# Turning the second down projection round: moving fp32r weights, parts made step by step

## The chip, the cores and the metric

The kernel runs on 8 NeuronCores of one Trainium2 chip (two dies of four cores). Time is in microseconds on the device, that of the slowest core, median of the runs. Each core computes 128 of the 1024 tokens of the output; there is no communication between cores.

## What is computed

Two transformer-like blocks one behind the other, all in float32. The change touches only the end of the second block, its gated feed-forward part and the last norm:

```python
h2 = _rmsnorm(x, norm2_g[l])
up = _dwconv_centred(h2 @ w_up[l], ffn_dw_w[l], ffn_dw_b[l])   # 1024 -> 2 x 2816, 3 taps along the tokens
gate, val = jnp.split(up, 2, axis=-1)
x = x + (jax.nn.gelu(gate, approximate=False) * val) @ w_down[l]  # 2816 -> 1024
...
return _rmsnorm(x, norm_f_g)
```

## The kernel before

Features lie on the partitions and tokens along the free dimension, in tiles of 128 features. The second block's projections work on a core's own 128 tokens (Q_N = 130 where the convolution needs a neighbour on each side).

**Weights.** They are one stream of tiles of 128x1024 float32 (512 KB). For the second block's own-token products SyncE's queue loads them in order into a ring of OWN_RING = 12 tiles, `w_own`; `load_own(m)` (L424) waits until tile m-12 is used up, which `own_freed` says. Other, earlier products of the kernel split each float32 operand in a high and a low fp32r part and add three products (L547: hi x hi, hi x lo, lo x hi); there ScalarE makes the high part of a weight tile (L1094) and GpSimd the low part (L489), once, at the very start, VectorE (L1294).

**TensorE.** `own_product` (L819) multiplies one weight tile, as eight stationary blocks of 128x128 in plain float32, by 130 moving tokens, into one of six banks of PSUM (`own_bank`: 0 to 4 and 6). The last stage has 44 such up tiles, in pairs: for each q of FT2 = 22 a gate tile 2q and a value tile 2q+1. Behind them comes the down projection (L944): for each of the KT = 8 output tiles 22 matmuls of 128x128 stationary weights by the 128 moving tokens of `up_act`, 176 in all. Each float32 matmul is two instructions in the profile. A last product with ones (L951) sums the squares.

**VectorE and ScalarE**, in this order by program, with q running over the 22 pairs. VectorE: evict tile 2q into `up_z` (L1762); `outer_taps(q-1)`, four operations (L1747, L1752); evict tile 2q+1; `gated(q-2)`, gelu(gate) x value into `up_act` (L1740). ScalarE: the two middle taps of q (L1245), which for q >= 2 wait for gated(q-2), whose buffers they overwrite; `gelu(q-1)` (L1236). All 22 tiles of `up_act` are kept.

**The end.** For each of the eight output tiles VectorE adds into `x_own` (L1773), ScalarE squares and multiplies by the gain (L1254, L1255), VectorE adds the squares (L1274). Then the root (L966, with a table load), the reciprocal (L1283), three multiplications (L378, one on GpSimd) and three stores.

Of the kernel before, what the change touches and what calls it, by code (L numbers as in the profile page):

```python
# [12 lines left out]
CORES = 8  # L13
P = 128
# [54 lines left out]
OUT_PARTS = [slice(0, 3), slice(3, 6), slice(6, KT)]  # L69
POOL_PARTS = (2,)  # L70
# [28 lines left out]
M_DOWN = M_UP + 2 * FT2  # L99
N_OWN = M_DOWN + FT2 * KT // KT  # L100
# [5 lines left out]
           ("norm1_g_2", 8), ("b_in_2", D_IN2 // P), ("norm2_g_2", 8), ("norm_f_g_2", 8), ("conv_dw_b_2", CT),  # L106
# [21 lines left out]
def two_blocks(nc, dram, out):  # L128
    ctx = ExitStack()
    with ctx:  # L130
# [140 lines left out]
        def bank_pair(n):  # L271
# [10 lines left out]
        NORM = {"mix1": 0, "mlp": 1, "final1": 2, "mix2": 3, "ffn": 4, "final2": 5}  # L282
        SQUARES = {"mix1": 0, "mlp": 1, "final1": 2, "ffn": 3, "final2": 4}
# [22 lines left out]
        own_used = sem("own_used")  # L306
# [11 lines left out]
        merged_ready, ffn_mid, ffn_conv, ffn_gelu, ffn_act = (  # L318
            sem(n) for n in ("merged_ready", "ffn_mid", "ffn_conv", "ffn_gelu", "ffn_act"))
        x_gained, y_out_ready, stored = sem("x_gained"), sems("y_out_ready", len(OUT_PARTS)), sem("stored")  # L320
# [18 lines left out]
        J_DOWN = J_UP + 2 * FT2  # L339
# [16 lines left out]
        def own_freed(m):  # L356

            if m >= M_DOWN:
                d, k = divmod((m - M_DOWN) * KT + KT - 1, FT2)
                if k < FT2 - 1:  # L360
                    whole = sum(((i * KT + KT - 1) % FT2) < FT2 - 1 for i in range(m - M_DOWN + 1))
                    return own_used, whole
                j = J_DOWN + d
            elif m >= M_UP:
                j = J_UP + m - M_UP
# [1549 lines left out]
```

## Time and profile before

| | us |
|---|---|
| median of 3 runs (1128.09 to 1257.72) | 1129.26 |
| the profiled execution | 1127.43 |
| its span on the slowest core (core 1) | 1125.2 |
| spans of all 8 cores | 1119.8 to 1125.2 |
| mean granted TensorE clock of the cores | 0.991 to 0.998 |

The profile is one execution, on its slowest core. A span is counted from the first to the last instruction; what lies around it is 1127.43 - 1125.2 = 2.2 us. In rows of the timeline an idle time in brackets is that of the engine just before the operation, with what ended it. The operation behind another on one engine often starts a little before the end that the row of the first gives.

### The profile page before, as it was taken

The numbers are of one execution on the slowest core, as the hardware profiler recorded it, in microseconds if no ns is written. First come the engines' busy times: TensorE is split into PE (matmuls) and PEld (weight loads), VectorE is DVE, ScalarE is ACT, GpSimd is POOL, SyncE is SP. The second block draws the span as 40 slices with busy tenths as digits, with TensorE's granted clock in tenths as the row PEclk, the third lists the DMA queues.
The fourth block names the chain that finished last, engine by engine and source line by source line (L and its number), as shares of the span: only waits on it lengthen the run. The fifth ranks groups of instructions, "written<-read, shape, count | busy, mean of one in ns | idle before, by whom it ended". The sixth has DMA issues, their size and how long they took to land.

```text
span 1125.2 us, 18497 instructions; the slowest of 8 cores (1119.8 to 1125.2 us)
## 1 busy us (share of the span) xinstructions
PE 1102.6 (98%) x7779; PEld 1058.1 (94%) x7779; DVE 497.5 (44%) x985; ACT 363.7 (32%) x595; POOL 327.2 (29%) x203
## 2 busy tenths in 40 slices
PE   9899999999979999999999999999999999999997
PEld 8788999989979999999999999999999888999997
DVE  5665564655785643321132113212464168445521
ACT  7333333433444332221122112212351444333311
POOL 1632232322323333343334333332432066000000
PEclk9999999999989999999999999999999999999999
DMA  8211111111104222222222222222172565499891
GB/s 275 89 43 52 38 43 52 39 57 38 57 19 149 91 69 82 75 83 87 67 83 77 76 76 75 94 75 76 38 246 92 167 208 161 155 321 296 292 300 46
DMA packets 37074, 125.49 MB, mean 112 GB/s; under 512 B 4592, under 2 KB 6128, under 8 KB 36992
## 3 DMA queue, kind: packets, MB, share of 16 engines
q1 hardware_dynamic: 36128, 123.78, 34.2%
q8 instruction: 62, 1.02, 0.4%
q10 hardware_dynamic: 864, 0.52, 0.2%
q14 instruction: 20, 0.16, 0.0%
HBM read 123.77 MB, written 0.52 MB: 110 GB/s over the span
## 4 chain that ended last, share of the span: by engine, by line
PE 93%; DVE 2%; ACT 1%; DMA 1%; issue 1%; SPq 1%; POOL 1%; DVEq 0%; POOLq 0%; ACTq 0%
PE psum L547 64%; PE psum L819 15%; PE psum L944 3%; PE psum L665 2%; DMA w_raw<-in_weights 1%; PE psum L878 1%; PE psum L721 1%; PE psum L554 1%; PE psum L850 1%; PE psum L683 1%; PE psum L734 1%; POOL w_lo L489 1%; PE psum L735 1%; PE psum L742 0%; PE psum L863 0%
## 5 line engine op out<-in xcount | busy, mean ns | idle before, releaser
L489 POOL TENSOR_TENSOR w_lo<-w_raw,w_hi 128x1024 fp32r<-128x1024 f32 x105 | 257.7, 2456 | 342.2 <-ACT w_hi L1094 334.9
L1094 ACT ACTIVATE w_hi<-w_raw 128x1024 fp32r<-128x1024 f32 x77 | 80.9, 1050 | 149.4 <-PE psum L547 146.7
L547 PE MATMUL psum<-up_hi,w_hi 128*128 128x304 f32 x512 | 114.2, 304 | 0.0
L547 PE MATMUL psum<-act_hi,w_hi 128*128 128x304 f32 x512 | 114.0, 304 | 0.0
L547 PE MATMUL psum<-act_lo,w_hi 128*128 128x304 f32 x512 | 113.9, 304 | 0.0
L547 PE MATMUL psum<-up_lo,w_hi 128*128 128x304 f32 x512 | 113.9, 304 | 0.0
L547 PE MATMUL psum<-act_hi,w_lo 128*128 128x304 f32 x512 | 112.6, 301 | 0.0
L547 PE MATMUL psum<-up_hi,w_lo 128*128 128x304 f32 x512 | 112.6, 301 | 0.0
L1507 DVE TENSOR_TENSOR x_t<-x_t,psum 128x608 f32<-128x608 f32 x40 | 31.3, 784 | 179.1 <-PE psum L547 179.1
L547 PE MATMUL psum<-h_hi,w_hi 128*128 128x304 f32 (+2 forms) x384 | 104.9, 355 | 3.3 <-POOL w_lo L489 2.8
L547 PE MATMUL psum<-h_lo,w_hi 128*128 128x304 f32 (+2 forms) x384 | 101.1, 345 | 0.0
L547 PE MATMUL psum<-h_hi,w_lo 128*128 128x304 f32 (+2 forms) x384 | 100.7, 344 | 0.0
L484 POOL CAST w_hi<-w_raw 128x1024 fp32r<-128x1024 f32 x27 | 29.6, 1097 | 206.5 <-PE psum L547 187.8
L1555 DVE TENSOR_TENSOR act_z<-psum,rinv 128x608 f32<-128x608 f32 x32 | 25.3, 791 | 145.1 <-PE psum L547 140.4
L547 PEld LDWEIGHTS psum<-up_lo,w_hi 128*128 128x128 f32 x512 | 84.6, 189 | 0.0
L547 PEld LDWEIGHTS psum<-act_lo,w_hi 128*128 128x128 f32 x512 | 84.6, 189 | 0.0
L547 PEld LDWEIGHTS psum<-up_hi,w_lo 128*128 128x128 f32 x512 | 84.1, 188 | 0.0
L547 PEld LDWEIGHTS psum<-act_hi,w_lo 128*128 128x128 f32 x512 | 84.1, 188 | 0.0
L547 PEld LDWEIGHTS psum<-up_hi,w_hi 128*128 128x128 f32 x512 | 83.6, 188 | 0.1
L547 PEld LDWEIGHTS psum<-act_hi,w_hi 128*128 128x128 f32 x512 | 83.6, 188 | 0.0
L819 PE MATMUL psum<-h,w_own 128*128 128x130 f32 x704 | 79.1, 274 | 0.0
L819 PEld LDWEIGHTS psum<-h,w_own 128*128 128x128 f32 x704 | 78.9, 190 | 0.0
(248 smaller groups left out, 1902.2 us busy)
## 6 DMA issues: line engine op xcount, KB each, us to landing
w_own<-in_weights SPq DMA_DIRECT2D x110, 512.0 KB, 5.6
w_raw<-in_weights SPq DMA_DIRECT2D x106, 512.0 KB, 3.9
x_in<-in_x_seq SPq DMA_DIRECT2D x8, 512.0 KB, 11.9
x_t<-in_x_seq SPq DMA_DIRECT2D x8, 304.0 KB, 6.6
bias<-in_bias SPq DMA_DIRECT2D x8, 304.0 KB, 4.2
pool_inv<-in_pool_inv SPq DMA_DIRECT2D x1, 608.0 KB, 15.1
pair_mask<-in_pair_mask ACTq DMA_DIRECT2D x1, 255.0 KB, 2.9
cols<-in_cols SPq DMA_DIRECT2D x1, 198.0 KB, 13.3
```

The lines of the kernel that those rows point to most:

```text
L484: pool.tensor_copy(hi, raw).then_inc(weight_hi, 1)
L489: pool.tensor_tensor(lo, raw, hi.bitcast(F32), ALU.subtract).then_inc(weight_split, 1)
L547: last = pe.matmul(psum[:, bank + t, 0:width], w, a[:, k, first + t * width:first + (t + 1) * width], start=(k == order[0] and j == 0), st ...
L554: last = pe.transpose(psum[:, bank + c // 4, c % 4 * P:(c % 4 + 1) * P], tile, ident[:, :])
L665: last = pe.matmul(psum[:, bank, tokens], left_t[:, l % 2, pair_of, :], right_t[:, l % 2, tokens], start=True, stop=True)
L683: last = pe.matmul(psum[:, bank, place * FIRST_W:(place + 1) * FIRST_W], k_t[:, c * CHUNK:(c + 1) * CHUNK], q_pair[:, c, :], start=True, s ...
L721: last = pe.matmul(psum[:, 4 + c // 4, c % 4 * P:(c % 4 + 1) * P], kd_tok[:, c, :], v_tok[:, c, :], start=True, stop=True)
L819: last = pe.matmul(psum[:, bank, 0:tokens], w_own[:, m % OWN_RING, k * P:(k + 1) * P], rhs[i], start=i == 0, stop=i == len(part) - 1)
L944: last = pe.matmul(psum[:, bank, 0:OWN], w_own[:, (M_DOWN + m) % OWN_RING, part * P:(part + 1) * P], up_act[:, k, :], start=k == 0, stop=k ...
L1094: act.activation(w_hi[:, n % SPLIT, :], w_raw[:, n % RAW, :], ACT.Copy).then_inc(act_weight_hi, 1)
L1507: dve.tensor_tensor(halves(x_t[:, d, 0:WIN]), halves(x_t[:, d, 0:WIN]), pair(bank), ALU.add)\
L1555: dve.tensor_tensor(halves(z), pair(bank), halves(rinv[:, :]), ALU.mult).then_inc(pair_read[bank // 2], 1)
```

## The change

The down projection is turned round. The stationary operand is now the activation tile of 128 features x 128 tokens, and the weights move: 128 rows of `w_down` by 512 output features, so that the tokens come to lie on the partitions of two banks of PSUM (5 and 6), which all 22 steps add to. Both operands are split in a high and a low fp32r part, and each down tile takes six matmuls (`down_product`). The high parts are made on ScalarE (`split_down`, `split_act`) and the low parts on VectorE (`down_weight_lo`, `ffn_lo_part`), inside the loop over q: the weight parts one step behind the pair, the activation parts three, the products four (DOWN_LAG). The split weights have four buffers, the activations' parts four, `up_act` two in place of 22. The down tiles come in the stream between the up tiles, in the order of `FFN_STREAM`; their place in the ring is free once both parts are made. `x_own` is put into the two banks by eight products with the identity behind the fourth up tile. The own-token banks from the branch stage on are five in place of six. The last norm works along the free dimension: two Squares that sum as they go, one addition, root and reciprocal of one column, two multiplications with the gain row, which is loaded on its own (512 KB), and two stores. GpSimd no longer has a part in the end.

```diff
-M_DOWN = M_UP + 2 * FT2
-N_OWN = M_DOWN + FT2 * KT // KT
+DOWN_LAG = 4
+FFN_ORDER = []
+for _q in range(FT2 + DOWN_LAG):
+    FFN_ORDER += [("up", 2 * _q), ("up", 2 * _q + 1)] if _q < FT2 else []
+    FFN_ORDER += [("down", _q - DOWN_LAG)] if _q >= DOWN_LAG else []
+N_OWN = M_UP + len(FFN_ORDER)
+DOWN_SPLIT, ACT_RING = 4, 4
+SPLIT_LAG = 1
+FFN_STREAM = []
+for _q in range(FT2 + SPLIT_LAG):
+    FFN_STREAM += [("up", 2 * _q), ("up", 2 * _q + 1)] if _q < FT2 else []
+    FFN_STREAM += [("down", _q - SPLIT_LAG)] if _q >= SPLIT_LAG else []
 RAW, SPLIT, OWN_RING = 3, 3, 12
...
-        (h2, up_act), end = row(A_X, ("h2", [P, KT, Q_N]), ("up_act", [P, FT2, OWN]))
+        (h2, up_act), end = row(A_X, ("h2", [P, KT, Q_N]), ("up_act", [P, 2, OWN]))
+        ffn_hi = at("ffn_hi", [P, ACT_RING, OWN], end, F32R)
+        ffn_lo = at("ffn_lo", [P, ACT_RING, OWN], end + ACT_RING * OWN * 4, F32R)
+        (final_sq, sum_2, rinv_tok), end = row(
+            end + 2 * ACT_RING * OWN * 4, ("final_sq", [P, 2, BANK]), ("sum_2", [P, 2]), ("rinv_tok", [P, 1]))
         assert end <= A_H
-        (up_gate, up_val, up_z, y_out), _ = row(A_REST, ("up_gate", [P, 2, OWN]), ("up_val", [P, 2, OWN]), ("up_z", [P, 4, Q_N]), ("y_out", [P, KT, OWN]))
+        down_hi = at("down_hi", [P, DOWN_SPLIT, D], A_H, F32R)
+        down_lo = at("down_lo", [P, DOWN_SPLIT, D], A_H + DOWN_SPLIT * 4 * KB, F32R)
+        (up_gate, up_val, up_z), end = row(A_REST, ("up_gate", [P, 2, OWN]), ("up_val", [P, 2, OWN]), ("up_z", [P, 4, Q_N]))
+        y_out = at("y_out", [P, D], end)
+        (gain_row,), end = row(A_H + 2 * DOWN_SPLIT * 4 * KB, ("gain_row", [P, D]))
+        assert end <= A_ACT
...
-            bank = (0, 1, 2, 3, 4, 6)[(j - M_BRANCH) % 6]
-            return bank, (j - M_BRANCH) // 6 + len(range(bank, M_BRANCH, 3)) * (bank < 3)
+            bank = (j - M_BRANCH) % 5
+            return bank, (j - M_BRANCH) // 5 + len(range(bank, M_BRANCH, 3)) * (bank < 3)
...
+            if m >= M_UP:
+                kind, i = FFN_STREAM[m - M_UP]
+                if kind == "down":
+                    return down_split, i + 1
+                j = J_UP + i
...
+                if m == M_UP + 8:
+                    sp.wait_ge(merged_ready, KT)
+                    sp.dma_start(gain_row[:, :], dram["gain_row"][:, :]).then_inc(gain_row_loaded, 16)
...
+            def down_product(k):
+                pe.wait_ge(ffn_split, k + 1)
+                pe.wait_ge(down_split, k + 1)
+                a_hi, a_lo = ffn_hi[:, k % ACT_RING, :], ffn_lo[:, k % ACT_RING, :]
+                for half in range(2):
+                    features = slice(half * BANK, (half + 1) * BANK)
+                    wh, wl = down_hi[:, k % DOWN_SPLIT, features], down_lo[:, k % DOWN_SPLIT, features]
+                    for j, (a, w) in enumerate(((a_hi, wh), (a_lo, wh), (a_hi, wl))):
+                        last = pe.matmul(psum[:, 5 + half, :], a, w, start=False, stop=k == FT2 - 1 and j == 2)
+                    if k == FT2 - 1:
+                        last.then_inc(down_half, 1)
+                if k < FT2 - 1:
+                    last.then_inc(down_used, 1)
+            for kind, i in FFN_ORDER:
+                if kind == "down":
+                    down_product(i)
+                    continue
+                own_product(J_UP + i, M_UP + FFN_STREAM.index((kind, i)), [h2[:, k, :] for k in range(KT)], Q_N, ready=h_ready["ffn"] if i == 0 else None)
                 if i == 1:
                     pe.wait_ge(sq_added, (SQUARES["ffn"] + 1) * (KT - 1))
                     pe.matmul(psum[:, 7, 0:Q_N], ones[:, :], sq2_sum[:, :], start=True, stop=True).then_inc(sq_total, 1)
-            for d in range(KT):
-                bank = own_begin(J_DOWN + d)
-                for k in range(FT2):
-                    m, part = divmod(d * FT2 + k, KT)
-                    if part == 0 or k == 0:
-                        own_arrived(M_DOWN + m)
-                    if d == 0:
-                        pe.wait_ge(ffn_act, k + 1)
-                    last = pe.matmul(psum[:, bank, 0:OWN], w_own[:, (M_DOWN + m) % OWN_RING, part * P:(part + 1) * P],
-                                     up_act[:, k, :], start=k == 0, stop=k == FT2 - 1)
-                    if part == KT - 1:
-                        if k < FT2 - 1:
-                            last.then_inc(own_used, 1)
-                last.then_inc(bank_done[bank], 1)
-            pe.wait_ge(sq_added, (SQUARES["final2"] + 1) * (KT - 1))
-            pe.matmul(psum[:, 7, 0:OWN], ones[:, :], sq2_sum[:, 0:OWN], start=True, stop=True)\
-              .then_inc(sq_total, 1)
+                if i == 3:
+                    for d in range(KT):
+                        pe.matmul(psum[:, 5 + d // 4, d % 4 * P:(d % 4 + 1) * P], x_own[:, d, HALO:HALO + OWN], ident[:, :],
+                                  start=d % 4 == 0, stop=False)
...
+            def split_down(k):
+                m = M_UP + FFN_STREAM.index(("down", k))
+                act.wait_ge(own_loaded[m % OWN_RING], 16 * (m // OWN_RING + 1))
+                if k >= DOWN_SPLIT:
+                    act.wait_ge(down_used, k - DOWN_SPLIT + 1)
+                act.activation(down_hi[:, k % DOWN_SPLIT, :], w_own[:, m % OWN_RING, :], ACT.Copy).then_inc(down_hi_ready, 1)
+            def split_act(k):
+                act.wait_ge(ffn_act, k + 1)
+                if k >= ACT_RING:
+                    act.wait_ge(down_used, k - ACT_RING + 1)
+                act.activation(ffn_hi[:, k % ACT_RING, :], up_act[:, k % 2, :], ACT.Copy).then_inc(ffn_hi_ready, 1)
             for q in range(FT2):
                 for part, buf in enumerate((up_gate, up_val)):
                     i, k = 2 * q + part, part * FT2 + q
@@ -1246,15 +1275,23 @@
                                    scale=col("ffn_dw_w_2", 2 * FT2 + k), bias=col("ffn_dw_b_2", k)).then_inc(ffn_mid, 1)
                 if q:
                     gelu(q - 1)
+                if q >= 3:
+                    split_act(q - 3)
+                if q:
+                    split_down(q - 1)
+            split_act(FT2 - 3)
+            split_down(FT2 - 1)
             gelu(FT2 - 1)
-            for d in range(KT):
-                act.wait_ge(*taken(J_DOWN + d))
-                act.activation(sq2[:, d, 0:OWN], x_own[:, d, HALO:HALO + OWN], ACT.Square).then_inc(sq_ready, 1)
-                act.activation(y_out[:, d, :], x_own[:, d, HALO:HALO + OWN], ACT.Copy, scale=col("norm_f_g_2", d))\
-                   .then_inc(x_gained, 1)
-            short_root("final2", rinv2[:, 0:OWN], psum[:, 7, 0:OWN], eps2)
+            split_act(FT2 - 2)
+            split_act(FT2 - 1)
+            act.activation(rinv_tok[:, :], ones[:, 0:1], ACT.Sqrt)
+            for half in range(2):
+                act.wait_ge(down_half, half + 1)
+                act.activation(final_sq[:, half, :], psum[:, 5 + half, :], ACT.Square, accum_out=sum_2[:, half:half + 1])\
+                   .then_inc(half_squared, 1)
+            act.wait_ge(mean_added, 1)
+            act.activation(rinv_tok[:, :], sum_2[:, 0:1], ACT.Sqrt, scale=1.0 / D, bias=eps2[:, :]).then_inc(tok_root, 1)
             store(act, 1)
...
-                dve.tensor_tensor(up_act[:, q, :], up_gate[:, q % 2, :], up_val[:, q % 2, :], ALU.mult).then_inc(ffn_act, 1)
+                if q >= 2:
+                    dve.wait_ge(ffn_split, q - 1)
+                dve.tensor_tensor(up_act[:, q % 2, :], up_gate[:, q % 2, :], up_val[:, q % 2, :], ALU.mult).then_inc(ffn_act, 1)
+            def ffn_lo_part(k):
+                dve.wait_ge(ffn_hi_ready, k + 1)
+                dve.tensor_tensor(ffn_lo[:, k % ACT_RING, :], up_act[:, k % 2, :], ffn_hi[:, k % ACT_RING, :].bitcast(F32), ALU.subtract)\
+                   .then_inc(ffn_split, 1)
+            def down_weight_lo(k):
+                m = M_UP + FFN_STREAM.index(("down", k))
+                dve.wait_ge(down_hi_ready, k + 1)
+                dve.tensor_tensor(down_lo[:, k % DOWN_SPLIT, :], w_own[:, m % OWN_RING, :], down_hi[:, k % DOWN_SPLIT, :].bitcast(F32),
+                                  ALU.subtract).then_inc(down_split, 1)
...
+                    ffn_lo_part(q - 3)
+                if q:
+                    down_weight_lo(q - 1)
             outer_taps(FT2 - 1)
             gated(FT2 - 2)
+            ffn_lo_part(FT2 - 3)
             gated(FT2 - 1)
-            for d in range(KT):
-                bank = own_done(J_DOWN + d)
-                x_d = x_own[:, d, HALO:HALO + OWN]
-                dve.tensor_tensor(x_d, x_d, psum[:, bank, 0:OWN], ALU.add).then_inc(bank_read[bank], 1)
-                if d >= 2:
-                    add_square("final2", d - 1, sq2_sum[:, 0:OWN], lambda e: sq2[:, e, 0:OWN])
-            add_square("final2", KT - 1, sq2_sum[:, 0:OWN], lambda e: sq2[:, e, 0:OWN])
-            invert_root("final2", rinv2[:, 0:OWN])
-            for i, part in enumerate(OUT_PARTS):
-                if i in POOL_PARTS:
-                    continue
-                dve.wait_ge(x_gained, part.stop)
-                scale_out(dve, part).then_inc(y_out_ready[i], 1)
+            ffn_lo_part(FT2 - 2)
+            down_weight_lo(FT2 - 1)
+            ffn_lo_part(FT2 - 1)
+            dve.wait_ge(half_squared, 2)
+            dve.tensor_tensor(sum_2[:, 0:1], sum_2[:, 0:1], sum_2[:, 1:2], ALU.add).then_inc(mean_added, 1)
+            dve.wait_ge(tok_root, 1)
+            dve.reciprocal(rinv_tok[:, :], rinv_tok[:, :]).then_inc(tok_inverse, 1)
+            dve.wait_ge(tok_inverse, 1)
+            dve.wait_ge(gain_row_loaded, 16)
+            for half in range(2):
+                features = slice(half * BANK, (half + 1) * BANK)
+                dve.scalar_tensor_tensor(y_out[:, features], psum[:, 5 + half, :], rinv_tok[:, 0:1], gain_row[:, features],
+                                         ALU.mult, ALU.mult).then_inc(y_out_ready[half], 1)
```

## Rows read from the trace of the kernel before

**Rows 1.** The page, part 1: busy time, share of the span, instructions

```profile
PE 1102.6 (98%) x7779; PEld 1058.1 (94%) x7779; DVE 497.5 (44%) x985; ACT 363.7 (32%) x595; POOL 327.2 (29%) x203
```

**Rows 2.** Chain that ended last, 1000 to 1126: start, length, what

```profile
1002.77 75.18 PE psum L819 x672
1077.95 39.32 PE psum L944 x352
```

**Rows 3.** Timeline, one step: start, length, engine, operation

```profile
1071.04 0.28 DVE L1740 TENSOR_TENSOR up_act<-up_gate,up_val 128x128 f32<-128x128 f32 x1
1071.41 0.49 ACT L1245 ACTIVATE up_gate<-up_z,cols 128x128 f32<-128x128 f32 x1 [2.50 <-DVE up_act L1740]
...
1072.20 0.29 ACT L1236 ACTIVATE up_gate<-up_gate 128x128 f32<-128x128 f32 x1
1072.62 0.29 DVE L1762 TENSOR_TENSOR up_z<-psum,ln_inv 128x130 f32<-128x130 f32 x1 [1.30 <-PE psum L819]
1072.83 0.34 DVE L1747 SCALAR_TENSOR_TENSOR up_gate<-up_z,cols,up_gate 128x128 f32<-128x128 f32 x1
...
1073.61 0.34 DVE L1752 SCALAR_TENSOR_TENSOR up_val<-up_z,cols,up_val 128x128 f32<-128x128 f32 x1
...
1074.62 0.28 DVE L1740 TENSOR_TENSOR up_act<-up_gate,up_val 128x128 f32<-128x128 f32 x1
```

**Rows 4.** Groups by line and form: count, busy, mean ns, idle before

```profile
L1094 ACT ACTIVATE w_hi<-w_raw 128x1024 fp32r<-128x1024 f32 x77 | 80.9, 1050 | 149.4 <-PE psum L547 146.7 <-DMA w_raw<-in_weights 2.7
...
L1180 ACT ACTIVATE prob_t<-psum 128x512 f32<-128x512 f32 x8 | 4.8, 596 | 3.2 <-PE psum L863 3.1
...
L966 ACT ACTIVATE rinv<-psum,eps 128x128 f32<-128x128 f32 x1 | 0.4, 368 | 0.0
...
L1294 DVE TENSOR_TENSOR w_lo<-w_raw,w_hi 128x1024 fp32r<-128x1024 f32 x1 | 1.2, 1224 | 0.0
...
L1576 DVE SCALAR_TENSOR_TENSOR gain_sum<-psum,rinv 128x608 f32<-128x608 f32 x1 | 0.8, 792 | 5.4 <-ACT rinv L961 5.4
...
L1166 ACT ACTIVATION_READ_ACCUMULATOR prob<-prob,neg_max 128x1 f32 x8 | 1.5, 186 | 0.0
...
L1633 DVE RECIPROCAL row_inv<-row_sum 128x1 f32<-128x1 f32 x8 | 1.3, 157 | 0.0
```

**Rows 5.** Chain of the whole span, one product of 512 columns

```profile
57.85 10.99 PE psum L547 x48
```

**Rows 6.** Stretches: engines' busy time, granted clock, DMA share, GB/s

```profile
995.00:1000.00 5.00, 5.00 (x47) 5.00 (x47) 1.94 (x9) 1.34 (x4) 0.00 (x0) 1.00 1.03 338
1003.00:1040.00 37.00, 37.00 (x333) 37.00 (x333) 19.85 (x73) 12.96 (x34) 0.00 (x0) 1.00 0.93 312
```

**Rows 7.** Timeline, ScalarE and VectorE at the stage's start

```profile
1007.40 1.28 ACT L1236 ACT_TABLE_LOAD   x1
...
1008.70 0.31 ACT L1236 ACTIVATE up_gate<-up_gate 128x128 f32<-128x128 f32 x1
...
1010.18 0.28 DVE L1740 TENSOR_TENSOR up_act<-up_gate,up_val 128x128 f32<-128x128 f32 x1
```

**Rows 8.** TensorE around its longest stand; stretches with granted clock

```profile
32.22 0.98 PE L547 MATMUL psum<-h_hi,w_hi 128*128 128x512 f32 x2 [2.79 <-POOL w_lo L489]
...
36.20 0.63 PE L547 MATMUL psum<-h_hi,w_lo 128*128 128x512 f32 x2
...
32.00:34.00 2.00, 1.78 (x5) 1.45 (x6) 1.90 (x2) 0.00 (x0) 2.00 (x2) 0.63 0.37 68
34.00:36.00 2.00, 2.00 (x7) 1.55 (x6) 1.23 (x1) 0.00 (x0) 1.92 (x2) 0.51 0.48 195
880.00:900.00 20.00, 18.80 (x122) 15.18 (x121) 3.33 (x11) 8.88 (x18) 0.00 (x0) 1.00 0.52 165
920.00:922.00 2.00, 2.00 (x8) 1.19 (x7) 0.95 (x5) 0.15 (x1) 1.84 (x4) 0.50 0.02 6
```

**Rows 9.** Timeline, the last multiplication on VectorE

```profile
1121.39 1.08 DVE L378 TENSOR_TENSOR y_out<-y_out,rinv 128x384 f32<-128x384 f32 x1
```

More of the change, by code:

```diff
@@ L317, in two_blocks @@
                              "ln_scaled", "ln_sig", "ln_ready"))
-        merged_ready, ffn_mid, ffn_conv, ffn_gelu, ffn_act = (
-            sem(n) for n in ("merged_ready", "ffn_mid", "ffn_conv", "ffn_gelu", "ffn_act"))
-        x_gained, y_out_ready, stored = sem("x_gained"), sems("y_out_ready", len(OUT_PARTS)), sem("stored")
+        merged_ready, ffn_mid, ffn_conv, ffn_gelu, ffn_act, ffn_hi_ready, ffn_split = (
+            sem(n) for n in ("merged_ready", "ffn_mid", "ffn_conv", "ffn_gelu", "ffn_act", "ffn_hi_ready", "ffn_split"))
+        down_hi_ready, down_split, down_used, down_half = (
+            sem(n) for n in ("down_hi_ready", "down_split", "down_used", "down_half"))
+        gain_row_loaded, half_squared, mean_added, tok_root, tok_inverse = (
+            sem(n) for n in ("gain_row_loaded", "half_squared", "mean_added", "tok_root", "tok_inverse"))
+        y_out_ready, stored = sems("y_out_ready", 2), sem("stored")
         block = ctx.enter_context(nc.Block())
@@ L356, in own_freed @@
         def own_freed(m):
-            if m >= M_DOWN:
-                d, k = divmod((m - M_DOWN) * KT + KT - 1, FT2)
-                if k < FT2 - 1:
[L361 to L365, printed above, removed]
+            if m >= M_UP:
[3 more added lines that the diff above has]
+                j = J_UP + i
             elif m >= M_OUT2:
@@ L373, in own_freed @@
             return bank_done[bank], uses + 1
-        def scale_out(engine, part):
-            y, n = y_out[:, part, :], part.stop - part.start
-            return engine.tensor_tensor(y, y, rinv2[:, 0:OWN].unsqueeze(1).to_broadcast([P, n, OWN]), ALU.mult)
         def store(engine, i):
-            part = OUT_PARTS[i]
+            half = slice(i * BANK, (i + 1) * BANK)
             engine.wait_ge(y_out_ready[i], 1)
-            engine.dma_start(out[part].rearrange("k p t -> p k t"), y_out[:, part, :]).then_inc(stored, 16)
+            engine.dma_start(out[:, half], y_out[:, half]).then_inc(stored, 16)
         def head_rows(u):
@@ L930, in _ @@
                 own_product(J_OUT2 + d, M_OUT2 + d, [merged[:, k, :] for k in range(KT)], Q_N, ready=None if d else merged_ready)
-            for i in range(2 * FT2):
-                own_product(J_UP + i, M_UP + i, [h2[:, k, :] for k in range(KT)], Q_N, ready=h_ready["ffn"] if i == 0 else None)
+            def down_product(k):
[16 more added lines that the diff above has]
+                own_product(J_UP + i, M_UP + FFN_STREAM.index((kind, i)), [h2[:, k, :] for k in range(KT)], Q_N, ready=h_ready["ffn"] if i == 0 else None)
                 if i == 1:
@@ L1854, in weight_stream @@
     tiles += [tile(w["w_out_2"], 0, d * P) for d in range(KT)]
-    for q in range(FT2):
-        tiles += [tile(w["w_up_2"], 0, q * P), tile(w["w_up_2"], 0, D_FF2 + q * P)]
-    down = np.concatenate([tile(w["w_down_2"], 0, d * P, FT2) for d in range(KT)], axis=1)
-    tiles += [down[:, i * D:(i + 1) * D] for i in range(FT2)]
+    for kind, i in FFN_STREAM:
+        tiles.append(tile(w["w_up_2"], 0, i % 2 * D_FF2 + i // 2 * P) if kind == "up" else w["w_down_2"][i * P:(i + 1) * P])
     return np.stack(tiles)
@@ L1888 @@
         "ident": np.eye(P, dtype=np.float32),
+        "gain_row": np.ascontiguousarray(np.broadcast_to(a["norm_f_g_2"].reshape(1, D), (P, D))).astype(np.float32),
         "pair_mask": np.concatenate(masks, axis=1).astype(np.float32),
@@ L1912 @@
     results = run(nc, maps, core_ids=list(range(CORES))).results
-    own = [np.asarray(results[core]["out"]).reshape(D, OWN).T for core in range(CORES)]
+    own = [np.asarray(results[core]["out"]).reshape(OWN, D) for core in range(CORES)]
     return np.ascontiguousarray(np.concatenate(own, axis=0)).reshape(1, SEQ, D)
```

23 lines of the change are left out of this document (7 added, 16 removed).

## The prediction

> **What bounds the kernel now.** I read the page first. The reader is to see in it that TensorE is busy in 98% of the span [rows 1], so that a change can only pay if TensorE's queue gets shorter, or if it stays fed. Then I read the chain of waits over the last 125 us [rows 2]: from 1002.77 to 1077.95 it is one unbroken run of matmuls of the up tiles (672 instructions, each fp32 matmul being two, in 75.18 us, so 0.112 us each and 8 x 2 x 0.112 = 1.79 us for a tile), then 352 instructions of the down projection in 39.32 us, again 0.112 us each. Nothing interrupts them. So TensorE sets the time in both, with 3.58 us for a step (a gate tile and a value tile) and 39.3 us for the products.
>
> The third view is the timeline of VectorE and ScalarE over one step [rows 3]. Both follow TensorE in a fixed order, and VectorE shows an idle time of 1.30 us "<-PE" before an eviction: there is slack, and it is TensorE that ends it. Over 1003 to 1040 us VectorE is busy 19.85 of 37 us, ScalarE 12.96 [rows 6].
>
> **The change on TensorE.** It removes 352 instructions, 39.3 us. It adds 22 x 2 x 3 = 132 matmuls with 512 moving fp32r columns. The nearest row is the h_hi/h_lo product, 48 matmuls of 512 columns (the same three-part form) in 10.99 us, 0.229 us each [rows 5]: 30.2 us, or 1.37 us for a down tile. It adds the eight products with the identity that put x_own into the banks, 16 instructions of 0.112 = 1.8 us. TensorE's queue gets 39.3 - 30.2 - 1.8 = 7.3 us shorter, and its step becomes 3.58 + 1.37 = 4.95 us. The Trainium skill (TensorE: Matmul & The Clock Gate, Back-to-back issue gap) gives N/2.4 + 2.5 ns for a warm matmul, 216 ns at 512 columns; the row has 229. By it a down tile would be an estimated 1.30 us and the 30.2 would be 28.5; the row decides.
>
> **The change on ScalarE and VectorE is the point of this forecast.** Each step now also holds, on ScalarE, the high parts of an activation tile (128x128) and of a weight tile (128x1024), and on VectorE the two low parts. By busy time both fit: VectorE gets 1.22 + 0.28 us more, ScalarE 1.05 + 0.29 [rows 4]. But the order closes a loop. In iteration q VectorE runs: eviction 2q, four outer taps of q-1, eviction 2q+1, gated(q-2), ffn_lo(q-3), down_weight_lo(q-1). ScalarE runs: two middle taps of q, gelu(q-1), split_act(q-3), split_down(q-1). The middle taps wait for gated(q-2), since they overwrite its buffer; that wait is already in the old trace (gated at 1071.04, tap at 1071.41 [rows 3]). Before, nothing in VectorE's queue waited for what ScalarE did behind it in the same iteration. Now down_weight_lo(q-1) waits for split_down(q-1), the last thing of ScalarE's iteration, and all of VectorE's next iteration is queued behind it, with the next gated at its end. So one whole pass over both engines lies in series:
>
> From the start of gated to the middle tap 0.37; two taps 0.79 (1071.41 to 1072.20); gelu 0.21 and split_act 0.21 (durations near 0.29, the next starts about 0.08 before the end, as everywhere in [rows 3]); split_down 1.05 (the w_hi row) and 0.04 to hand it over; down_weight_lo 1.22 by the only VectorE row of that form, 1.14 to the next start [rows 4]; eviction 0.21; four taps of 0.26, 1.04 (1072.83 to 1073.61 are three); eviction 0.21. The sum is 5.27 us. TensorE needs 4.95. **The step is set by the loop, 5.27 us, and no longer by TensorE**, from the second step on, also in the first four steps where TensorE has only 3.58 us of work.
>
> Can TensorE keep ahead? down(q-4) waits for ffn_lo(q-4), which is 2.0 us behind gated of iteration q-1 (0.37 + 0.79 + 0.21 + 0.30 + 0.04 + 0.28). It is done 1.37 later, and the tiles 2q+2 and 2q+3 follow at 5.2 and 6.9 us, whereas VectorE asks for them at 9.1 and 10.3 (two periods less 1.46, and less 0.21). The slack is over 3 us, also with five banks in place of six. In the branch stage each product is evicted before the next ends, so the sixth bank costs nothing; if I am wrong there it is one eviction, 0.3 us.
>
> **Where the loop starts and ends.** The first gelu starts at 1008.70 after its table load [rows 7]. Then split_down(0) at 8.91, down_weight_lo(0) at 10.01, and 1.14 + 0.21 + 1.04 + 0.21 later the first gated, at 1012.61 where it was 1010.18. The next period has no split_act, 5.06; eighteen of 5.27 follow: the gated of iteration 21 is at 1112.5. TensorE's last up tile is done at about 1108.9 (down(16) at 1104.0, then 1.37 and 3.58). Behind the loop: 2.67 to down_weight_lo(20), 1.14, outer taps 1.04, gated(20) 0.21, ffn_lo(19) done 0.28 later, at 1117.9. TensorE, which has done down(18) at 1114.5 to 1115.9 and stood before and after it, runs down(19) to down(21): 18 x 0.229 = 4.1, and 0.2 for the last to land, 1122.2. down_weight_lo(21) and ffn_lo(21) are ready at 1119.7, in time.
>
> **The clock in that tail.** Standing from 1110.6 to 1114.5 and from 1115.9 to 1117.9 is new. The nearest row: TensorE stood 2.79 us until 32.22, and its clock was 0.63, then 0.51 (of 2.4 GHz, so the 1.2 GHz level) in the next two stretches; its ten matmuls from 32.22 to 36.20 took 3.98 us where ten of 0.229 are 2.29, so 1.7 us were lost [rows 8]. I take 1.5 us; bounds are 0 and 3.6 (half clock for the whole 4.1 us, less what has returned).
>
> **The end of the kernel.** Before: from 1117.27 to 1122.47 (last multiplication, 1121.39 + 1.08) and 2.7 us for the store to the end of the span [rows 9]. After, behind the last matmul: second Square of 512 from PSUM 0.60 and its accumulator 0.19, overlapping to 0.71; an addition of one column, as the reciprocal, 0.15; Sqrt of one column, between 0.15 and the 0.37 of 128 columns, I take 0.19; reciprocal 0.16; two products of 512 from PSUM, 0.79 at 608 columns, so 0.69 and 0.61; four hand-overs 0.16: 2.67 [rows 4]. The Sqrt table (1.28 us) is loaded while TensorE works on down(19) to (21), so it is hidden; if Square had to bring back a table of its own, 2 x 1.28 = 2.6 us would return; in this trace no Square starts with a load, so I take 0 and keep 2.6 for the range. The store again 2.7 (512 KB in two parts, as before in three).
>
> **The sum.** 1122.2 + 1.5 + 2.67 + 2.7 = 1129.1 us of span against 1125.2: +3.9. The profiled execution took 1127.43, so it would be 1131.3. Of the runs shown, the lowest is 1128.09 and the median 1129.26, 0.7 and 1.8 above the profiled one; in between I forecast 1132.5.
>
> **What costs nothing, and its cover.** Transfers: three tiles of 524288 B in 5.27 us are 298 GB/s; before it was 312 GB/s at a share of 0.93, with 338 at full share in 995 to 1000 us [rows 6]. The rate is no higher than before; only at the start do the down tiles crowd in, and there VectorE is the slower. If TensorE ran at its 4.95, it would want 318 GB/s, 0.95 of the queues. SP's queue now waits for down_split between up tiles: the load of tile 2q+10 can start 3.9 us behind gated of iteration q and is wanted some 19 us behind, against about 6 to land. The gain_row transfer (512 KB, 1.6 us of all queues) lies behind merged_ready, among loads with over 10 us to spare. ScalarE's wait for down_used is over 5 us old when asked.
>
> **Rivals.** (a) The loop doesn't bind: the hand-overs or the two 1024-wide parts cost 0.32 us less together, or are overlapped in a way that I overlook, and TensorE sets the step with 4.95. The last up tile ends at 1077.95 + 1.79 + 17 x 1.37 = 1103.0, gated of iteration 21 at 1103.3, 9.3 us earlier than above: 1123. For it: TensorE is the bound in all the old stage. Against: the sum of rows, each with a start beside it. Chance 0.15.
> (b) The loop is longer: more waits in each queue at 0.05 us, a slower pass while 300 GB/s are written beside it. 0.25 us a step is 20 x 0.25 = 5 us, 1137.5. Chance 0.09, beyond that range 0.03.
> (c) Slower: the clock falls in the stage itself. Standing 0.32 us in each step, TensorE is busy 94% of the time. At 1.2 GHz its step is 9.9 us, far over the loop; twenty such steps add 93 us, four add 19 (1151), five (23 us) decide for slower by over 2%. From 920 to 922 us, with TensorE busy throughout, it had fallen to 0.50. Against: from 880 to 900 us it was busy 18.80 of 20 us and the clock stayed 1.00 [rows 8]. Chance 0.04. The Trainium skill (TensorE: Matmul & The Clock Gate, What's actually happening) has the slow level as the default that only activity releases; by that rule idle steps are a danger, and the trace agrees for 2.8 us of standing, not for short stands.
> (d) The change does what it may seem to do, 7.3 us off TensorE with a shorter tail and no stand at the end: 1127.43 - 7.3 - 2.5 = 1117.6. It needs the loop away and ffn_lo earlier. Chance 0.04.
>
> **The numbers.** The forecast case has 0.65. 2% is 22.6 us, about what a measurement of this kernel can tell from no change; only (c) and something unforeseen go beyond it. Within 2%: 0.94; slower 0.045; faster 0.015. The range takes in (a) below and (b) with the Square loads above: 1121 to 1139. The forecast case's own range is 1129 to 1136.
>
> **What would show each step.** In the new timeline: a period of about 5.27 us between two gateds, with an idle time before down_weight_lo that ends "<-ACT down_hi"; the evictions without an idle time "<-PE"; TensorE with an idle of 0.3 us a step that ends on ffn_lo or down_lo; busy matmuls of 0.229 us; the DMA share below 0.95; stands of 3.9 and 2.0 us at the end with PEclk near 0.5 behind them; no table load between the Squares and the root. A period of 4.95 with evictions that wait for TensorE makes (a) right. PEclk below 0.9 in 1020 to 1100 makes (c) right.

## The result, and the profile after

The changed kernel takes 1131.6 us in the median of 19 runs beside 1128.75 for the kernel before, a ratio of 1.0024 (95% interval 1.0015 to 1.0033): by the ratio 2.7 us slower, and within the 2% that this case calls no change. Medians are of all executions; ratios, here and below, compare those in which no die was slowed against the rest (their median is 1130.6 us for the changed kernel). In two more series the ratio was 1.0029 (1.0018 to 1.0041) and 1.0026 (1.0015 to 1.0037). The forecast was 1132.5 us with a range of 1121 to 1139.

The head of the page of the changed kernel, core 6; it answers to [rows 1]:

```profile
span 1127.1 us, 18190 instructions; the slowest of 8 cores (1123.2 to 1127.1 us)
...
PE 1100.0 (98%) x7573; PEld 1045.1 (93%) x7573; DVE 523.1 (46%) x1015; ACT 385.2 (34%) x628; POOL 326.5 (29%) x202
```

The span grew from 1125.2 to 1127.1 us, while TensorE's busy time fell by 2.6 us, to 1100.0.

The timeline of one step of the changed kernel, with the columns of [rows 3] (start, length, engine, line, operation; in brackets the engine's idle time before it). L1779 is gated, L1274 the middle taps, L1251 gelu, L1265 the activation's high part and L1784 its low part, L1259 the weight's high part and L1791 its low part, L1814 the eviction, L1799 and L1804 the outer taps, L949 a product:

```profile
1064.69 0.28 DVE L1779 TENSOR_TENSOR up_act<-up_gate,up_val 128x128 f32<-128x128 f32 x1
1065.07 0.49 ACT L1274 ACTIVATE up_gate<-up_z,cols 128x128 f32<-128x128 f32 x1 [3.00 <-DVE up_act L1779]
...
1065.85 0.29 ACT L1251 ACTIVATE up_gate<-up_gate 128x128 f32<-128x128 f32 x1
1066.05 0.29 ACT L1265 ACTIVATE ffn_hi<-up_act 128x128 fp32r<-128x128 f32 x1
1066.25 1.04 ACT L1259 ACTIVATE down_hi<-w_own 128x1024 fp32r<-128x1024 f32 x1
1066.38 0.29 DVE L1784 TENSOR_TENSOR ffn_lo<-up_act,ffn_hi 128x128 fp32r<-128x128 f32 x1 [1.40 <-ACT ffn_hi L1265]
1066.72 0.19 PEld L949 LDWEIGHTS psum<-down_hi,ffn_hi 128*128 128x128 f32 x1 [0.17 <-DVE ffn_lo L1784]
...
1067.33 1.23 DVE L1791 TENSOR_TENSOR down_lo<-w_own,down_hi 128x1024 fp32r<-128x1024 f32 x1 [0.66 <-ACT down_hi L1259]
...
1068.47 0.29 DVE L1814 TENSOR_TENSOR up_z<-psum,ln_inv 128x130 f32<-128x130 f32 x1
1068.67 0.34 DVE L1799 SCALAR_TENSOR_TENSOR up_gate<-up_z,cols,up_gate 128x128 f32<-128x128 f32 x1
...
1069.72 0.29 DVE L1814 TENSOR_TENSOR up_z<-psum,ln_inv 128x130 f32<-128x130 f32 x1
1069.92 0.28 DVE L1779 TENSOR_TENSOR up_act<-up_gate,up_val 128x128 f32<-128x128 f32 x1
```

From gated at 1064.69 to gated at 1069.92 are 5.23 us. The reader should follow one thing from row to row: each begins as soon as the one that it needs has ended, on the other engine or its own. gated, 0.38 later the middle taps, gelu, high part, high part of the weights, 1.08 later the low part (idle 0.66 before it, ended by ScalarE), 1.14 later the eviction, and so on to the next gated. The eviction, which in [rows 3] had stood 1.30 us for TensorE, has no idle time at all. The middle tap shows an idle time of 3.0 us ahead of it, ended by gated: that is ScalarE waiting for the rest of its own loop to come round.

The stretch from 1040 to 1078 us, with the columns of [rows 6] (length; busy time and instructions of PE, PEld, DVE, ACT, POOL; granted clock; DMA share; GB/s):

```profile
1040.00:1078.00 38.00, 38.00 (x276) 34.56 (x275) 22.70 (x65) 16.71 (x37) 0.00 (x0) 1.00 0.94 303
```

TensorE reads as busy throughout, although it has 4.98 us of work in 5.23: ends of matmuls are modelled. Its wait shows only as a first product that starts 0.34 us ahead of the second, where 0.23 is the pitch, and as idle time of the weight loads. VectorE is busy 60% and ScalarE 44% of the stretch, and yet they set the pace. The two new wide operations, by line and form, and ScalarE's wait for gated (us in all, times, longest):

```profile
L1791 DVE TENSOR_TENSOR down_lo<-w_own,down_hi 128x1024 fp32r<-128x1024 f32 x22 | 27.0, 1226 | 17.7 <-ACT down_hi L1259 17.7
L1259 ACT ACTIVATE down_hi<-w_own 128x1024 fp32r<-128x1024 f32 x22 | 22.9, 1042 | 0.0
...
ACT up_gate L1274 <- DVE up_act L1779: 60.1, 20, 3.0
```

### The profile page after: what moved, and what is told of

It reads as the page before. It is cut to its first block, busy times and chain, and to the rows that moved or that the text cites. A ratio compares the mean times of both kernels' runs of the same rounds, so it can differ in the third digit from the quotient of the medians.

```text
span 1127.1 us, 18190 instructions; the slowest of 8 cores (1123.2 to 1127.1 us)
## 1 busy us (share of the span) xinstructions
PE 1100.0 (98%) x7573; PEld 1045.1 (93%) x7573; DVE 523.1 (46%) x1015; ACT 385.2 (34%) x628; POOL 326.5 (29%) x202
## 4 chain that ended last, share of the span: by engine, by line
PE 80%; DVE 7%; ACT 5%; issue 4%; DMA 1%; SPq 1%; POOL 1%; DVEq 0%; ACTq 0%; POOLq 0%
PE psum L555 64%; PE psum L827 6%; PE psum L673 2%; ACT down_hi L1259 2%; DVE conv L1700 2%; DMA w_raw<-in_weights 1%; PE psum L729 1%; PE psum L886 1%; DVE up_z L1814 1%; PE psum L562 1%; ACT up_val L1274 1%; PE psum L691 1%; DVE up_val L1804 1%; PE psum L742 1%; POOL w_lo L503 1%
## 5 line engine op out<-in xcount | busy, mean ns | idle before, releaser
L555 PEld LDWEIGHTS psum<-act_lo,w_hi 128*128 128x128 f32 x512 | 84.6, 189 | 0.0
L555 PEld LDWEIGHTS psum<-up_lo,w_hi 128*128 128x128 f32 x512 | 84.6, 189 | 0.0
L827 PEld LDWEIGHTS psum<-h,w_own 128*128 128x128 f32 x704 | 81.7, 190 | 1.5
L827 PE MATMUL psum<-h,w_own 128*128 128x130 f32 x704 | 82.0, 274 | 0.0
```

The source lines that it names most:

```text
L555: last = pe.matmul(psum[:, bank + t, 0:width], w, a[:, k, first + t * width:first + (t + 1) * width], start=(k == order[0] and j == 0), st ...
L827: last = pe.matmul(psum[:, bank, 0:tokens], w_own[:, m % OWN_RING, k * P:(k + 1) * P], rhs[i], start=i == 0, stop=i == len(part) - 1)
```

## The experiments

Three theories of why the kernel didn't get shorter stood against each other: the loop through both queues (the prediction's); TensorE itself or the transfers, whose rows read 100% and 0.94; and the mere amount of work on ScalarE and VectorE. The first four runs shared one chip, on which the kernel before took 1154.65 us, because several cores have a lower granted clock there in part of the span (0.81 up to about 1054 us on core 6 of the first experiment); so ratios count there, and rows are taken from cores with a mean clock of 0.99 or more.

### Opening the loop

```diff
             for q in range(FT2):
+                if q:
+                    split_down(q - 1)
                 for part, buf in enumerate((up_gate, up_val)):
...
                     split_act(q - 3)
-                if q:
-                    split_down(q - 1)
```

> Only ScalarE's order changes: split_down(q-1) stands ahead of the two middle taps of q, where ScalarE stands idle 3.0 us in the changed kernel, and no longer behind them. Loop theory: down_weight_lo no longer waits for what follows gated in the same iteration, the loop opens, the evictions wait for TensorE again and the period between two gateds falls from 5.23 to TensorE's 4.95 or 5.0 us; gated of the last iteration near 1103 in place of 1111.8, and behind it the same tail, so a span near 1117.5 and a ratio to the kernel before near 0.994. Rival TensorE or transfers are the bound at 5.23 (the profile shows TensorE 100% busy and DMA at a share of 0.94): period unchanged, span 1127. Rival sum of work on VectorE: unchanged too.

Ratio to the kernel before 0.9943 (0.992 to 0.9965). Two starts of gated on core 5, and its waits (engine and operation, what it waited for, us in all, times, longest):

```profile
1058.75 0.28 DVE L1779 TENSOR_TENSOR up_act<-up_gate,up_val 128x128 f32<-128x128 f32 x1
...
1063.73 0.28 DVE L1779 TENSOR_TENSOR up_act<-up_gate,up_val 128x128 f32<-128x128 f32 x1
...
ACT up_gate L1276 <- DVE up_act L1779: 52.1, 20, 3.0
...
DVE up_z L1814 <- PE psum L827: 8.7, 18, 2.0
```

The period is 4.98 us, and VectorE waits for TensorE again. The same work in the same queues, only one instruction moved within its queue, gives back what the change had cost and more. The spans of its six cores with a mean clock of 0.99 or more are 1113.1 to 1118.7 us, beside 1123.2 to 1127.1 for the changed kernel.

### The same copy on the loop and off it

On the loop:

```diff
                 if q:
+                    copy_again(q - 1)      # copies w_own into down_hi once more
                     split_down(q - 1)      # now waits for copy_again too
```

> The changed kernel with one more copy of the weight tile (128x1024, 1.04 us) on ScalarE in each of 21 iterations, directly ahead of split_down, which waits for it. Loop theory: every period grows by the copy and its hand-over, 1.04 + 0.08 = 1.1 us, to 6.3; 20 periods and the start, so about 22 us: a span near 1149 and a ratio near 1.022. Rival TensorE or transfers set the period: ScalarE is busy 2.2 of 5.2 us and has room, so the time stays within 2 us of 1127.

Ratio 1.0214 (1.0174 to 1.0254). Core 4:

```profile
1060.49 0.28 DVE L1791 TENSOR_TENSOR up_act<-up_gate,up_val 128x128 f32<-128x128 f32 x1
...
1066.89 0.28 DVE L1791 TENSOR_TENSOR up_act<-up_gate,up_val 128x128 f32<-128x128 f32 x1
...
DVE down_lo L1803 <- ACT down_hi L1262: 42.3, 21, 4.3
```

Off the loop, at the head of the iteration:

```diff
             for q in range(FT2):
+                if q:
+                    copy_again(q - 1)
                 for part, buf in enumerate((up_gate, up_val)):
```

> The same 21 copies on ScalarE, but at the head of each iteration, ahead of the middle taps' wait for gated. Loop theory: they lie in the 3.0 us in which ScalarE stands, nothing waits for them, the period stays 5.23 and the span 1127 (within 1 us). Rival: it is ScalarE's amount of work, or its access to memory beside the other engines, that counts and not the place: then it costs as much as the copy in the loop, about 22 us.

Ratio 0.9999 (0.9985 to 1.0013). Core 0:

```profile
1062.40 0.28 DVE L1792 TENSOR_TENSOR up_act<-up_gate,up_val 128x128 f32<-128x128 f32 x1
...
1067.63 0.28 DVE L1792 TENSOR_TENSOR up_act<-up_gate,up_val 128x128 f32<-128x128 f32 x1
...
ACT up_gate L1287 <- DVE up_act L1792: 41.1, 20, 2.1
```

Both kernels give ScalarE 21 more copies of 1.04 us, and in both split_down waits for the copy. In one place the period is 6.40 us, 1.17 more; in the other it is 5.23 as without them, and ScalarE's wait for gated shrinks from 60.1 to 41.1 us, by the work that went into it. Between the two kernels lie 0.0215 of 1154.65, 25 us (20 to 30 by the intervals). So it is the place and not the amount: work in the loop costs in full, and work in the stand left the period as it was. The 25 us agree with 21 times 1.17 (24.6); the forecast of 22 us was low, for the hand-overs added 0.13 and not 0.08 us and the first iteration has its share too.

### Less work for TensorE

```diff
-                    for j, (a, w) in enumerate(((a_hi, wh), (a_lo, wh), (a_hi, wl))):
+                    for j, (a, w) in enumerate(((a_hi, wh),)):
```

> The changed kernel with two in place of six matmuls for each down tile: the two products with a low part are left out of the down projection (so its output has less precision), the low parts are still made. TensorE's step falls from 4.98 to 4.05 us. Loop theory: period unchanged at 5.23; only down(19) to down(21) at the end get shorter, at most 12 x 0.233 = 2.8 us, span 1124 to 1125. Rival TensorE sets the period: 0.93 x 18 = 17 us less, span about 1107. Clock theory: TensorE stands 1.2 us a step, 23%; if that costs the clock, the granted clock falls below 0.9 between 1020 and 1105 and, with 3.58 us of work at half clock being 7.2, the time grows by many us.

Ratio 0.9974 (0.9961 to 0.9988), against 0.9999 for the kernel above, whose period is the same: 2.9 us less, give or take 2. Core 5:

```profile
1058.32 0.28 DVE L1779 TENSOR_TENSOR up_act<-up_gate,up_val 128x128 f32<-128x128 f32 x1
...
1063.55 0.28 DVE L1779 TENSOR_TENSOR up_act<-up_gate,up_val 128x128 f32<-128x128 f32 x1
...
1040.00:1078.00 38.00, 31.54 (x252) 29.59 (x251) 23.55 (x66) 15.58 (x35) 0.00 (x0) 1.00 0.89 305
```

The period is 5.23 us to the hundredth with two thirds of the products gone. TensorE now reads 31.5 of 38 us, and only the end of the kernel can gain from it. There the 2.8 us of the forecast did not come in full on this core: from its last gated in the loop to the end of the last product it took 8.6 us beside 9.8 on core 6 of the changed kernel, for the six last products came behind stands of 4.49 and 2.11 us and took 3.19 us at a granted clock of 0.50. The unchanged period rules TensorE out as the bound of the changed kernel. The share of 0.94 of the transfers doesn't bound it either: with the loop opened, they run at a share of 1.01 and 333 GB/s in the version with the better order below, at a period of 4.98 us.

The same cut in the kernel with the loop opened:

> e1 (split_down at the head of ScalarE's iteration) with two in place of six matmuls for a down tile (the products with low parts are left out, so the output has less precision). If TensorE sets e1's period of 4.98 us, this one gets shorter, unlike the same cut in the changed kernel. How far: TensorE alone would need 4.05. Loop theory: the next loop goes through ffn_lo: gated to its high part done 1.37 + 0.30 + 0.04, ffn_lo 0.21, down_weight_lo 1.14, eviction 0.21, taps 1.04, eviction 0.21, so 4.52 us. Loop theory 4.52, pure TensorE theory 4.05, transfers as e1's bound (share 0.99) 4.9 to 5.0. About 20 x 0.46 + 2.8 = 12 us under e1 by the first.

Ratio 0.9867 (0.9851 to 0.9884), 0.0059 (6.7 us) under the kernel of the next section. Two starts of gated on core 2, and its end:

```profile
1047.51 0.28 DVE L1779 TENSOR_TENSOR up_act<-up_gate,up_val 128x128 f32<-128x128 f32 x1
...
1051.99 0.28 DVE L1779 TENSOR_TENSOR up_act<-up_gate,up_val 128x128 f32<-128x128 f32 x1
...
1098.89 1.22 PE L949 MATMUL psum<-down_hi,ffn_hi 128*128 128x512 f32 x2 [3.76 <-DVE ffn_lo L1784]
...
1100.00:1105.00 5.00, 3.30 (x7) 1.63 (x6) 3.26 (x10) 3.13 (x8) 0.00 (x0) 0.53 0.00 0
```

The period is 4.48 us, forecast 4.52 by the second loop and 4.05 by TensorE alone. So TensorE sets the period of the opened kernel, and close behind it comes a second, shorter loop, whose sum the new period fits: gated, middle taps, gelu, split_act, ffn_lo, down_weight_lo, eviction, taps. The gain over the whole is smaller than the 12 us that were written down against the first experiment's kernel, whose end is 1.1 us longer than that of the next section. From the first gated to that of the last iteration it took 84.6 us (1012.25 to 1096.85) beside 91.8 (1013.33 to 1105.16) in the kernel of the next section, 7.2 us less, not 9.2, since there the first two periods are 3.58 us anyway. At the end next to nothing is gained: TensorE stands 3.76 us, and its clock then reads 0.53 from 1100 to 1105 us, so that from that last gated to the end of the last product it takes 7.8 us beside 8.0.

### A better order

```diff
                 if q >= 2:
                     gated(q - 2)
+                if q:
+                    down_weight_lo(q - 1)
                 if q >= 3:
                     ffn_lo_part(q - 3)
-                if q:
-                    down_weight_lo(q - 1)
...
             ffn_lo_part(FT2 - 2)
-            down_weight_lo(FT2 - 1)
             ffn_lo_part(FT2 - 1)
+            down_weight_lo(FT2 - 1)
```

(with split_down at the head of ScalarE's iteration, as in the first experiment)

> e1, and on VectorE down_weight_lo ahead of ffn_lo in each iteration, and the last one behind the last ffn_lo. Period unchanged at TensorE's 4.98 us. At the end down(18) waits less and down(19) can start about 1.4 us earlier behind the last up tile, so 1 to 1.5 us under e1: ratio to the kernel before near 0.993, ratio to the changed kernel near 0.990.

1120.02 us beside 1128.65: ratio 0.9926 (0.9916 to 0.9936), 0.0103 under the changed kernel in the same series. Core 3:

```profile
1045.40 0.28 DVE L1779 TENSOR_TENSOR up_act<-up_gate,up_val 128x128 f32<-128x128 f32 x1
...
1050.38 0.28 DVE L1779 TENSOR_TENSOR up_act<-up_gate,up_val 128x128 f32<-128x128 f32 x1
...
1040.00:1078.00 38.00, 38.00 (x290) 35.85 (x289) 24.74 (x67) 17.80 (x40) 0.00 (x0) 1.00 1.01 333
```

This is the version that beats both kernels, by 8.4 us (0.0074 of 1128.65) the one before. It was forecast at 0.993. That its tail is better than the first experiment's by 1 to 1.5 us can't be read from ratios of two chips. In the timelines the last product starts 7.6 us behind the last-but-two gated in this one (1105.16 to 1112.73) and 8.7 us in the other (1098.59 to 1107.28), 1.1 us apart.

### The low part on GpSimd

Here down_weight_lo goes from VectorE's queue to GpSimd's, which is idle in this stage; ScalarE's order is the changed kernel's.

> The changed kernel in its order, but the low part of the weights is made on GpSimd, which is idle in this stage, in place of VectorE. ScalarE's order is unchanged, split_down is still last in its iteration. Loop theory: what closed the loop was VectorE's queue waiting for it; with that wait gone from VectorE the period falls to TensorE's 4.98, a time near e6. GpSimd needs 2.46 us a tile. Rival: the loop is ScalarE's own amount of work or split_down itself: period stays 5.23. Rival: VectorE's operations get slower beside GpSimd, as 1.77 against 1.22 us for 1024 columns at the start of the kernel: then the period can stay above 5.

1136.49 us, ratio 1.0072 (1.0058 to 1.0086): slower than the changed kernel. Rows of core 5 around one such operation:

```profile
1052.62 0.35 DVE L1802 SCALAR_TENSOR_TENSOR up_gate<-up_z,cols,up_gate 128x128 f32<-128x128 f32 x1
1052.69 2.51 POOL L545 TENSOR_TENSOR down_lo<-w_own,down_hi 128x1024 fp32r<-128x1024 f32 x1 [2.96 <-ACT down_hi L1264]
...
1052.89 2.46 DVE L1802 SCALAR_TENSOR_TENSOR up_val<-up_z,cols,up_val 128x128 f32<-128x128 f32 x1
...
1055.47 0.27 DVE L1784 TENSOR_TENSOR up_act<-up_gate,up_val 128x128 f32<-128x128 f32 x1
...
1060.94 0.28 DVE L1784 TENSOR_TENSOR up_act<-up_gate,up_val 128x128 f32<-128x128 f32 x1
```

The period is 5.47 us. The last outer tap, 0.34 us long by itself, starts 0.20 us behind GpSimd's operation and lasts 2.46 us: it ends 0.15 us behind GpSimd's (1052.69 + 2.51 = 1055.20), and the eviction behind it starts at 1055.27. The loop closes again, now through GpSimd: 2.68 us from gated to the start of its operation (1055.47 to 1058.15), 2.51 for that and 0.27 to the next gated are 5.46. The first theory's step, that VectorE no longer waits in its queue for split_down, came true, and its conclusion did not: VectorE waited for GpSimd inside an operation, and for longer. The last of the written rivals holds, in a stronger form than the 1.77 us that it named. The Trainium skill (SBUF — State Buffer, Who interferes with whom) says that a VectorE instruction with two inputs in SBUF contends with a GpSimd instruction that reads SBUF, that the ports which the two engines share are locked exclusively, and that the order of issue decides who blocks. The trace agrees: the tap has two SBUF inputs and came second, and 2.1 us were added to it.

### The clock at the end

The prediction had put 1.5 us on the clock behind TensorE's stands at the end. In the first profile of the changed kernel the slowest core, 6, didn't lose them, so the term was tested by itself: products without a use fill TensorE's stands.

```diff
                 if kind == "down":
                     down_product(i)
+                    for _ in range({FT2 - 5: 13, FT2 - 4: 3}.get(i, 0)):
+                        pe.matmul(psum[:, 7, 0:Q_N], ident[:, :], h2[:, 0, :], start=True, stop=True)
                     continue
```

> The changed kernel with TensorE kept busy where it stands at the end: 13 products of no use (128x130, 0.224 us each, 2.9 us) into a free bank behind down(17), where it stood 3.56 us, and 3 (0.7 us) behind down(18), where it stood 0.4 to 1.4. Clock theory: in the changed kernel's two profiles 4 and 6 of the 8 cores took 5.2 to 6.2 us from the first matmul of down(19) to the last of down(21), the others 4.07. With the stands filled all eight take 4.07, and the kernel, as its slowest core, gains 0 to 2 us: ratio to the changed kernel 0.998 to 1.000. Rival: the longer times of those cores come from something else (late parts, memory): they stay. Fillers that run too long would show as a later start of down(18).

1129.7 us, ratio 1.0011 (1.0002 to 1.002). The changed kernel in the same series:

> The changed kernel beside it on the same chip: ratio to the kernel before 1.002 to 1.003 again, and some of its cores with 5.2 to 6.2 us for the last three products.

1131.74 us, ratio 1.0026 (1.0015 to 1.0037). First and last matmul of down(19) to down(21) on its core 7:

```profile
1115.19 0.80 PE L949 MATMUL psum<-down_hi,ffn_hi 128*128 128x512 f32 x1 [1.52 <-DVE ffn_lo L1784]
...
1121.45 0.40 PE L949 MATMUL psum<-down_lo,ffn_hi 128*128 128x512 f32 x1
```

The same on core 3 of the kernel with the stands filled, with the first group of fillers:

```profile
1112.62 3.06 PE L959 MATMUL psum<-h,ident 128*128 128x130 f32 x26
...
1119.68 0.50 PE L949 MATMUL psum<-down_hi,ffn_hi 128*128 128x512 f32 x1 [1.00 <-DVE ffn_lo L1786]
...
1123.75 0.39 PE L949 MATMUL psum<-down_lo,ffn_hi 128*128 128x512 f32 x1
```

6.26 us against 4.07; the granted clock is 0.50 from 1115 to 1118 us in the first and 1.00 from 1115 to 1124 in the second. With the stands filled all eight cores take 4.06 to 4.08; in the three profiles of the changed kernel 4, 6 and 5 of the eight took 4.9 to 6.3. The other series of the changed kernel:

> The changed kernel itself, to have it on the same chip as the three below. Ratio to the kernel before 1.0024 as measured; on cores that run at a lower clock it should be less, at 1.000 or under it, since there TensorE's 39 us of removed products cost more and the loop on VectorE and ScalarE costs the same.

1131.97 us, ratio 1.0029. By these ratios the kernel with idle products is 0.0015 (1.7 us) faster; the intervals overlap, so the gain in time is likely and not shown. That the loss on the last tiles goes with the lower clock behind the stands is shown by the rows of all cores. The forecast for this other series, that the changed kernel does better against the kernel before on cores at a lower clock, stays untested, as its chip had none; the 0.9999 of the copy off the loop, whose period is the changed kernel's, is the only sign of it.

## Why the prediction was right

**The loop.** The sum of rows gave 5.27 us a period, the trace shows 5.23 (each term within 0.01). It was to be set by the loop and not by TensorE, and the first four runs show that: moving one instruction, adding a copy in and outside the loop, and cutting TensorE's work each did to the period what the loop says.

**Start and end of the loop.** The first gated was forecast at 1012.61, and that of the last of the 22 iterations at 1112.5. The rows of the start, then of the end:

```profile
1009.99 1.23 DVE L1791 TENSOR_TENSOR down_lo<-w_own,down_hi 128x1024 fp32r<-128x1024 f32 x1 [3.13 <-ACT down_hi L1259]
...
1012.58 0.28 DVE L1779 TENSOR_TENSOR up_act<-up_gate,up_val 128x128 f32<-128x128 f32 x1
...
1017.61 0.28 DVE L1779 TENSOR_TENSOR up_act<-up_gate,up_val 128x128 f32<-128x128 f32 x1
```

```profile
1111.77 0.28 DVE L1779 TENSOR_TENSOR up_act<-up_gate,up_val 128x128 f32<-128x128 f32 x1
...
1113.80 0.79 PE L949 MATMUL psum<-down_hi,ffn_hi 128*128 128x512 f32 x1 [3.56 <-DVE ffn_lo L1784]
...
1114.39 0.63 PE L949 MATMUL psum<-down_hi,ffn_lo 128*128 128x512 f32 x1
...
1117.13 0.50 PE L949 MATMUL psum<-down_hi,ffn_hi 128*128 128x512 f32 x1 [0.41 <-DVE ffn_lo L1784]
...
1121.21 0.39 PE L949 MATMUL psum<-down_lo,ffn_hi 128*128 128x512 f32 x1
...
1122.55 0.29 ACT L1294 ACTIVATE rinv_tok<-sum,eps 128x1 f32<-128x1 f32 x1 [0.23 <-DVE sum L1832]
...
1123.08 1.41 DVE L1839 SCALAR_TENSOR_TENSOR y_out<-psum,rinv_tok,gain_row 128x512 f32<-128x512 f32 x2
```

The first gated is at 1012.58 and that of the last iteration at 1111.77; the 0.7 us between forecast and row are eighteen times 0.04. TensorE's stand before down(18) was forecast as 3.9 us and reads 3.56. The last ffn_lo that down(19) needs was forecast to be ready at 1117.9, and down(19) starts at 1117.13. The second stand, forecast as 2.0 us, reads 0.41 here, because down(18) ran at the lower clock and filled most of it.

**The clock.** 0 or 0.9 to 2.2 us by core, forecast as 1.5. On the slowest core of the first profile the clock fell at the end of the stand and was back when down(19) started, the 0.63 us products of down(18) show it, so that the loss fell on down(18) alone, where nothing waited. On the cores where it reached into down(19) it cost what was written down.

**The end.** From the last product's end, 1121.6 us, to the last multiplication's, 1124.5, it took 2.9 us, forecast 2.67: the root of one column took 0.29, not 0.19, and the two multiplications 1.41, not 1.30. Square needed no table. The store took 2.6, forecast 2.7.

**The sum.** The span was forecast to grow by 3.9 us and grew by 1.9; the parts of the difference are the clock's 1.5 (a core without it was profiled), 0.7 of the loop, and 0.2 the other way. In runs the kernel grew by 2.7. That the total came within 0.9 us is in part luck: the profiled execution was to take 1131.3 us and took 1129.22, and the median was to lie 1.2 above it and lies 2.4 above, so two misses partly cancel. And the upper rivals together, (b) with the Square loads, give 1137.5 + 2.6 = 1140.1, which the stated range of 1121 to 1139 did not quite take in; neither came.

**What was smaller or other than put.** The idle of 0.3 us a step was to be seen as TensorE's; it shows on its weight loads. Rival (a) was a step of 4.95 and 1123 us, 0.5% under the kernel before; with the loop opened by the one moved line the step is 4.98 and the ratio 0.9943, so the rival had the right price for a kernel that wasn't this one. The danger of rival (c) was priced by standing of 0.32 us a step. The kernel with less work for TensorE reads as standing 17% of the stage with the clock at 1.00, so (c)'s falls from short stands did not come. The clock did fall in the steps of the kernel with the copy on the loop, once, on five of the six cores with a mean clock of about 0.99; on core 4:

```profile
1017.50 0.79 PE L950 MATMUL psum<-down_hi,ffn_hi 128*128 128x512 f32 x1 [3.06 <-DVE ffn_lo L1796]
...
1018.00:1020.00 2.00, 2.00 (x6) 1.52 (x5) 0.76 (x1) 1.12 (x2) 0.00 (x0) 0.50 0.81 309
```

A stand of 3.06 us ahead of the first down product was followed by 0.50 in the next stretch, which is the 1.2 GHz level. On core 5 the same stand (3.07 us) was followed by no fall, and the stands of 0.9 to 1.4 us in the later steps brought none on any of these cores. The falls here, in [rows 8] (2.79 us) and at the end (3.56 us) each came behind one long stand, and such a stand did not always bring one. The fall from 920 to 922 us in [rows 8], without a stand, no run here explains.

## What to carry to other kernels

When work is added to two in-order queues, adding busy times says nothing; write down for each queue what every instruction waits for, and look for a closed path: its sum is the least that the period can be, whatever the shares read. Then move the instruction that closes it to where its engine stands: here one moved line turned the change into a gain of 0.57% on the kernel before, and with the second move the kernel was 1.03% under the changed one, while the products saved on TensorE had been worth nothing by themselves. A row that reads 100% busy is no proof of a bound; cut that engine's work, and see whether the period moves.

## What had not been expected

A rival had said that VectorE would get slower beside GpSimd, but not how much: an operation of 0.34 us lasted 2.46 us beside a 1024-wide GpSimd operation that had begun 0.20 us before it, so idle GpSimd was no free place for that work. The transfers ran at 333 GB/s at a share of 1.01 and still held nothing up. And sixteen products without a use, put where TensorE stood, kept the clock of all eight cores at 1.00 for the last three tiles (4.06 to 4.08 us).
